# Four-unit weight groups: the two kinds of product of two units at a time, in alternating order

## What was changed

A turned group's units are taken in twos where both lie within one call of `units`. The first two run their long products first (H0 H1 L0 L1), the next two their short ones first (L2 L3 H2 H3), and a group always starts with the long ones. Both units of a pair give their slots back in the second pass. In a stage's first group the pair waits for the inputs of both units before it starts. On ScalarE and VectorE the last steps of a turned group (gate's tanh and its product, the activation's high and low parts of up1 and up2) are put out of `turned_group` into `turned_group_end`, which runs after the next unit's split instead of before it. Arithmetic and number of instructions on the data are the same.

```diff
--- before.py
+++ after.py
@@ -452,7 +452,7 @@
 
 
         def tensor_program(e):
-            done = [0]
+            done, low_first = [0], [False]
 
             def input_landed(g, u):
 
@@ -486,7 +486,7 @@
                                     start=False, stop=(kt == g.kts - 1))
                 last.then_inc(s["w_used"], 1)
 
-            def high_products(u):
+            def high_products(u, ends):
 
                 g, pair, slot = groups[group_of[u]], group_banks(group_of[u]), u % SPLIT_SLOTS
                 both = turned_in(g.stage)
@@ -497,10 +497,10 @@
                         last = e.matmul(pair[c][:, :], hi_w[:, slot, at:at + P],
                                         both[:, kt].rearrange("p h t -> p (h t)"), start=(kt == 0),
                                         stop=(kt == g.kts - 1), skip_group_check=True)
-                    if (u - g.first) % 2:
+                    if ends:
                         last.then_inc(s["w_used"], 1)
 
-            def low_products(u):
+            def low_products(u, ends):
 
                 g, pair, slot = groups[group_of[u]], group_banks(group_of[u]), u % SPLIT_SLOTS
                 both = turned_in(g.stage)
@@ -510,20 +510,19 @@
                         kt, at = (u - g.first) * g.per + k, k * TURNED_COLS + c * P
                         last = e.matmul(pair[c][:, 0:TOK], lo_w[:, slot, at:at + P], both[:, kt, 0, :],
                                         start=False, stop=(kt == g.kts - 1), skip_group_check=True)
-                    if (u - g.first) % 2 == 0:
+                    if ends:
                         last.then_inc(s["w_used"], 1)
 
-            def turned_products(u):
-
-                if (u - groups[group_of[u]].first) % 2:
-                    low_products(u)
-                    high_products(u)
-                else:
-                    high_products(u)
-                    low_products(u)
+            def turned_products(u, n, low_first):
+
+                for v in range(u, u + n):
+                    (low_products if low_first else high_products)(v, False)
+                for v in range(u, u + n):
+                    (high_products if low_first else low_products)(v, True)
 
             def units(n):
-                for u in range(done[0], done[0] + n):
+                u, end = done[0], done[0] + n
+                while u < end:
                     g = groups[group_of[u]]
                     if g.kind != "turned":
                         e.wait_ge(s["w_lo"], u + 1)
@@ -533,11 +532,17 @@
                     if g.fresh:
                         input_landed(g, u)
                     if g.kind == "turned":
-                        turned_products(u)
+                        two = (u - g.first) % 2 == 0 and u < g.last and u + 1 < end
+                        if two and g.fresh:
+                            input_landed(g, u + 1)
+                        turned_products(u, 1 + two, low_first[0])
+                        low_first[0] = not low_first[0] and u + two < g.last
+                        u += 1 + two
                         continue
                     for c in range(2):
                         product(u, c)
-                done[0] += n
+                    u += 1
+                done[0] = end
 
             def last_units(n):
 
@@ -1014,6 +1019,10 @@
                             e.wait_ge(s["act_lo1_done"], pair - 1)
                         e.activation(conv1[:, pair % 2, c], out, ACT.Identity, bias=gain("convb", tile),
                                      scale=gain("conv2", tile)).then_inc(s["conv_base"], 1)
+
+            def turned_group_end(g):
+
+                pair = g.part
                 if g.stage == "gate":
                     e.wait_ge(s["conv_taps"], 4 * pair + 4)
                     e.activation(prod1[:, pair % 2], conv1[:, pair % 2], ACT.Tanh,
@@ -1076,6 +1085,8 @@
             def units(n):
                 for u in range(done[0], done[0] + n):
                     split_hi(u + SPLIT_SLOTS - 1)
+                    if u - 1 in out_at:
+                        turned_group_end(groups[out_at[u - 1]])
                     if u in out_at:
                         g = groups[out_at[u]]
                         (turned_group if g.kind == "turned" else straight_group)(g, out_at[u])
```

## What the kernel has to compute

```python
# first block
h = rmsnorm(x, attn_norm)
q_a, k_a, v_a, q_b, k_b, v_b, q_c, k_c, v_c = split_columns(h @ w_qkv)
y = concatenate([diff_attention(...), stick_breaking_attention(...), chunk_band_attention(...)])
x = x + y @ w_o
h = rmsnorm(x, ffn_norm)
g = causal_dwconv(h @ w_gate, conv_w, conv_b)      # three taps along the tokens; 5632 columns
u = h @ w_up
x = x + (silu(g) * u) @ w_down
x = rmsnorm(x, final_norm)
# second block
h = rmsnorm_2(x, g_mix)
c_q, c_kv, k_rope, q_d, k_d, v_d, q_idx, k_idx, w_idx = split(h @ w_in)
x = x + concatenate([mla_mixer(...), dsa_mixer(...)]) @ w_out
x = x + memory_cross_attention(rmsnorm_2(x, g_cross), rmsnorm_2(mem, g_mem), ...)
hm = rmsnorm_2(x, g_mlp)
x = x + square(relu(hm @ w_up_2)) @ w_down_2       # 8192 columns between
return rmsnorm_2(x, g_final)
```

## Baseline

| what | value |
|---|---|
| median of 3 runs | 2365.74 us (2364.39 to 2365.76) |
| profiled execution, own time | 2365.81 us |
| its span | 2364.0 us |
| TensorE matmul (PE) busy | 2345.7 us, 99% |
| TensorE weight load (PEld) busy | 2000.7 us, 85% |
| VectorE (DVE) busy | 1573.5 us, 67% |
| ScalarE (ACT) busy | 1233.3 us, 52% |
| chain that ended last | PE 95%, DVE 3%, ACT 1%, issue 1% |
| granted TensorE clock | 0.999 |

### One profiled run, no edit

One profiled execution on the slowest core, in us unless ns is written; L12 is line 12 of the kernel. 1 busy time (PEld: TensorE's weight loads), 2 busy tenths in 40 slices (PEclk: granted clock), 3 DMA queues, 4 the chain that ended last, 5 costly groups with the idle time before them and its releaser, 6 DMA issues.

```text
span 2364.0 us, 31610 instructions
## 1 busy us (share of the span) xinstructions
PE 2345.7 (99%) x12203; PEld 2000.7 (85%) x12203; DVE 1573.5 (67%) x2466; ACT 1233.3 (52%) x1894; POOL 5.2 (0%) x12
## 2 busy tenths in 40 slices
PE   9999999999999999999999999999999999999998
PEld 8888888888888888888887888888888888888887
DVE  6787777777777657755667655666766556556555
ACT  6566566655555435544556555556544444444443
POOL 0000000000000000000000000000000000000000
PEclk9999999999999999999999999999999999999999
DMA  7544455455555564575564545654565655665664
GB/s 242 191 159 165 141 163 161 162 207 183 179 206 186 196 194 180 179 231 187 172 199 142 186 147 154 199 180 148 180 195 192 194 190 191 193 190 187 214 195 152
DMA packets 119061, 432.11 MB, mean 183 GB/s; under 512 B 13392, under 2 KB 13664, under 8 KB 118400
## 3 DMA queue, kind: packets, MB, share of 16 engines
q1 hardware_dynamic: 117504, 424.10, 55.0%
q0 software_dynamic: 976, 5.39, 0.6%
q10 hardware_dynamic: 432, 0.60, 0.1%
HBM read 427.93 MB, written 2.11 MB: 182 GB/s over the span
## 4 chain that ended last, share of the span: by engine, by line
PE 95%; DVE 3%; ACT 1%; issue 1%; DMA 0%; SPq 0%; DVEq 0%; ACTq 0%
PE bank L497 29%; PE bank L483 15%; PE bank L485 15%; PE bank L484 15%; PE bank L511 15%; DVE lo_w L1450 1%; PE bank L561 1%; DVE xT L1619 0%; PE bank L783 0%; PE bank L911 0%; PE bank L605 0%; PE bank L627 0%; PE bank L766 0%; PE bank L591 0%; ACT hi_w L988 0%
## 5 line engine op out<-in xcount | busy, mean ns | idle before, releaser
L1450 DVE TENSOR_TENSOR lo_w<-raw_w,hi_w 128x1024 fp32r<-128x1024 f32 x804 | 964.3, 1219 | 536.6 <-ACT hi_w L988 535.4
L988 ACT ACTIVATE hi_w<-raw_w 128x1024 fp32r<-128x1024 f32 x804 | 832.6, 1052 | 585.4 <-PE bank L485 402.7
L497 PE MATMUL bank<-xT,hi_w 128*128 128x512 f32 x3008 | 724.8, 391 | 1.5 <-DVE xT L1619 1.5
L497 PEld LDWEIGHTS bank<-xT,hi_w 128*128 128x128 f32 x3008 | 551.5, 188 | 107.9 <-DVE xT L1619 1.7
L511 PEld LDWEIGHTS bank<-xT,lo_w 128*128 128x128 f32 x3008 | 387.0, 191 | 15.3 <-issue 0.3
L511 PE MATMUL bank<-xT,lo_w 128*128 128x256 f32 x3008 | 393.4, 283 | 0.1
L483 PE MATMUL bank<-hi_w,act_hi 128*128 128x512 f32 x864 | 336.4, 389 | 0.0
L485 PE MATMUL bank<-hi_w,act_lo 128*128 128x512 f32 x864 | 336.1, 389 | 0.0
L484 PE MATMUL bank<-lo_w,act_hi 128*128 128x512 f32 x864 | 336.1, 389 | 0.0
L483 PE MATMUL bank<-hi_w,xT 128*128 128x512 f32 (+1 forms) x672 | 266.0, 396 | 0.1
L485 PE MATMUL bank<-hi_w,xT 128*128 128x512 f32 (+1 forms) x672 | 261.0, 388 | 0.0
(11 more groups left out here) (339 smaller groups left out, 1597.8 us busy)
## 6 DMA issues: line engine op xcount, KB each, us to landing
raw_w<-in_w_up SPq DMA_DIRECT2D x216, 512.0 KB, 4.1
raw_w<-in_w_down SPq DMA_DIRECT2D x216, 512.0 KB, 3.6
raw_w<-in_w_gate SPq DMA_DIRECT2D x88, 512.0 KB, 3.6
raw_w<-in_w_in SPq DMA_DIRECT2D x72, 512.0 KB, 4.1
raw_w<-in_w_qk SPq DMA_DIRECT2D x64, 512.0 KB, 4.3
raw_w<-in_w_v SPq DMA_DIRECT2D x32, 512.0 KB, 3.9
raw_w<-in_w_o SPq DMA_DIRECT2D x32, 512.0 KB, 3.5
raw_w<-in_w_out SPq DMA_DIRECT2D x32, 512.0 KB, 3.7
```

Of the source, the lines that this page charges most:

```text
L497: last = e.matmul(pair[c][:, :], hi_w[:, slot, at:at + P], both[:, kt].rearrange("p h t -> p (h t)"), start=(kt == 0), stop=(kt == g.kts - ...
L988: e.activation(hi_w[:, u % SPLIT_SLOTS, 0:unit_cols[u]], raw_w[:, u % RAW_SLOTS, 0:unit_cols[u]], ACT.Copy).then_inc(s["w_hi"], 1)
L1450: e.tensor_tensor(lo, raw_w[:, u % RAW_SLOTS, 0:unit_cols[u]], hi.bitcast(F32), ALU.subtract).then_inc(s["w_lo"], 1)
```

## Timing with the edit

The kernel now needs 0.55% more time.

The changed kernel takes 2378.16 us (2377.62 to 2378.71) beside 2365.16 us for the kernel before: 1.0055 of it, 95% interval 1.0044 to 1.0065. It is 13.0 us slower, outside the forecast range. The profiled spans differ by 2376.9 - 2364.0 = 12.9 us.

What follows compares the result with a forecast made beforehand. TensorE was taken to bound the kernel, busy 2345.7 of 2364.0 us. With 0 to 2 us gained from fewer switches and about 1 us lost, it predicted 2365 us, range 2357 to 2371.

Steps and rivals of the forecast that it cites:

- The step that failed: MLP stages: last unit's low part wanted after 6.5 us, two splits take 2.27, over 4 us left, so no stall.
- The moved steps: Group-end steps put behind the next split: claimed no longer to stand in the way of the last unit's splits.
- The switches: TensorE changing between long and short products: about 192 fewer, at 0 to 10 ns each, 0 to 2 us gained.
- The joint wait: First groups only, pair waiting for both units' inputs: 1 us allowed in all.
- The slower case that was named: qk groups: shorter notice meets VectorE busy with attention, half a microsecond in each of 16, about 2374 us; slower's chance 0.16.

## Looking back

### Why the prediction was wrong

**What decided it.** The change cost 13.0 us (2365.16 to 2378.16), and 10.9 of them are one wait: in each of 21 gate and up1 pairs TensorE waited 0.42 us for the low part of the up1 group's last unit, and the eight products behind the wait took 0.10 us longer. The pair that begins with its short products wants that part 6.5 us after the group starts, where the order before wanted it after 8.4. Its split stands in program order behind the gate's steps, and the part was ready only after 6.9 us. With that one split moved up between the steps of the gate's two tiles, and all else as in the change, the kernel took 2367.3 us and the waits were gone.

When that part is ready, in us after the group's start, was measured with both orders of the products and both places of the group-end steps (alike in all but the first one or two of the 22 pairs):

| | steps ahead of the split | steps behind it |
|---|---|---|
| order of before, wanted after 8.4 | 7.6 | 5.9 |
| new order, wanted after 6.5 | 8.6 | 6.9 |

Moving the steps wins 1.7 us in either order. The new order loses 1.0 us in either place; by these numbers the part would have come 0.6 us early without that loss.

**The step that failed.** The prediction allowed two splits of 1.05 + 1.22 = 2.27 us before the low part is due and found over 4 us left for the group-end steps, so "no stall is expected in the MLP stages". The 4.2 us left were right; the steps themselves were never added up, and what the new order does to them was put at nothing. In the trace they take from the first copy at 715.17 us to the split at 720.33, 5.2 us, of which 4.6 lie behind the group's start at 715.8. So the low part came at 722.62 instead of 722.26 us. Of those 5.2 us ScalarE worked only about 1.8; 1.81 and 1.59 us it sat idle for VectorE, while a split whose slot was free from about 716 us on stood behind these steps. Busy shares of 51% and 66% did not show this: a step that waits on another engine holds all behind it, and counts as idle. The Trainium skill, page "TensorE: Matmul & The Clock Gate", section "Architectural detail: the array is 16× 32×32, not 1× 128×128", says that ScalarE and VectorE take their instructions strictly in order; this trace agrees: that split began only at 720.33.

The kernel before would have shown how long the steps are, but not that the new order lengthens them:

```profile
706.52 1.23 DVE L1450 TENSOR_TENSOR lo_w<-raw_w,hi_w 128x1024 fp32r<-128x1024 f32 x1 [1.54 <-ACT hi_w L988]
707.26 0.39 ACT L1009 ACTIVATE product<-bank 128x256 f32<-128x256 f32 x1 [0.77 <-PE bank L497]
707.68 0.42 DVE L1464 SCALAR_TENSOR_TENSOR product<-bank,product 128x256 f32<-128x256 f32 x1
...
712.74 0.63 ACT L1019 ACTIVATE steps<-steps 128x512 f32<-128x512 f32 x1 [1.07 <-DVE steps L1476]
...
714.36 4.63 DVE L1450 TENSOR_TENSOR lo_w<-raw_w,hi_w 128x1024 fp32r<-128x1024 f32 x4 [0.25 <-ACT hi_w L988]
...
715.35 2.08 PE L511 MATMUL bank<-xT,lo_w 128*128 128x256 f32 x16
```

Here the group starts at about 708.0. The low part is ready at 714.36 + 1.22 = 715.6, and the eight products that want it begin halfway through the short run, at 715.35 + 8 x 0.120 = 716.3: the old order had 0.7 us to spare. With the tanh (712.74) and what hangs on it put behind the split, and the old order kept, the steps were over 3.6 us after the group's start, within the 4.2. In the changed kernel they took 4.6. The low split of the group's third unit is what came between: here it is over at 707.75, just as the first tile has been copied out (707.65), and VectorE goes on with the tile at 707.68. In the changed kernel that unit's slot comes back 1.0 us later, since both units of a pair give theirs back in the second pass; the copy is done at 715.54, the low split at 716.53, and VectorE starts on the tile at 716.44, 0.9 us late. This share of the slots is read from the traces; no run gave that slot back early in the new order.

**The moved steps.** That they no longer stand in the way of the split was right, and they were worth far more than the prediction saw: with the new order and the steps in their old place the wait was 2.1 us a pair and the kernel took 2428.8 us (one run, about 12 us of it from a lower clock, see the last section), and with the steps moved and the old order it took 2365.8, as before. They are what the new order needed, and took away most of its price, not all.

**The switches.** That they cost almost nothing was right, and decides that there was nothing to win: 0.02 us for a group of four units, 1.9 us in 96 groups, within the 0 to 2 us forecast.

**The joint wait.** For waiting on two units' inputs in first groups 1 us was allowed. It cost 0.88 us in each of two stages, gate and up2, 1.8 us in all: the long products of the pair's second unit had to wait for its input anyway, but now those of the pair's first unit do as well.

**The slower case that was named.** It placed the trouble in the qk groups, with VectorE busy on attention. Right that the shorter notice would meet other work, wrong in the place and the engine: in the 16 qk groups only one low part held TensorE for long (1.6 us), and there VectorE sat idle for the high part (1.83 us), which stood behind small steps and a table load of 1.28 us on ScalarE. The stretch that cost was the one whose group-end steps pass back and forth between the two engines.

**What is not shown.** That the waits in qk and for joint inputs would go with their own remedies was not tried; their prices are read from the trace. With the 21 waits gone the kernel was still about 2 us over the one before, and +1.8 + 1.6 - 1.9 = +1.5 us of this is accounted for.

### What to carry to other kernels

When a reorder makes an operand due sooner, find the instruction that produces it in its engine's program and add up all that stands ahead of it there, with the idle time of the waits in between, from the release to the due time; the engine's busy share does not show it. Then ask which slots the new order gives back later, and what the work that takes them will stand in front of: here that was 1.0 us of the 4.6, and the whole of the miss. Read TensorE's lost time from the starts of its products against their regular spacing: the idle column gave 6.9 us for waits that cost 21 x 0.52 + 1.6 = 12.5 us. The Trainium skill, page "Perfetto Trace Analysis", section "Tensor Engine Instruction (MATMUL, LD_WEIGHTS)", says that the profiler estimates the end of a matmul, which fits: 0.26 us of idle stood for 0.42 us in the starts here.

### What the runs showed of the hardware that was not expected

A short wait can cost more than its length. After a break of 0.42 us the next eight short products took 1.06 instead of 0.96 us, and after one of 2.1 us no more than that. But after eight of the 21 breaks of 2.1 us, in the one run with the new order and the steps in their old place, the granted clock fell to half, 1.2 of 2.4 GHz, although TensorE was working again by then; why after these eight is not shown. Stretches of that run (us, then busy us and count of PE, PEld, DVE, ACT and POOL, granted clock, DMA share, GB/s):

```profile
548.30:551.40 3.10, 1.14 (x10) 0.93 (x9) 2.85 (x3) 2.80 (x3) 0.00 (x0) 1.00 0.00 0
551.70:555.10 3.40, 3.40 (x10) 2.62 (x9) 1.04 (x1) 0.00 (x0) 0.00 (x0) 0.50 0.81 314
555.10:559.00 3.90, 3.90 (x18) 3.23 (x18) 2.58 (x4) 1.72 (x3) 0.00 (x0) 1.00 0.38 131
```

In the first, TensorE was busy for 1.14 of 3.10 us and at full clock; in the second it worked throughout, at 0.50, and ten products took 3.40 us where 18 took 3.90 right after. Eight such stretches cost about 12 us. The changed kernel, with waits of 0.42 us, had none in these stages, and its mean clock was 0.999 as before.
